# Reordering the first transfers of a hybrid attention and short-convolution step: a third of a weight piece and one tile part lead

### Which function is being tuned?

```python
h = rmsnorm(x, norm_g)
proj = h @ w_in
q, k, v, g_a, f_pre, cb, cc, ch, g_c = jnp.split(proj, SPLIT_POINTS, axis=-1)
q = rmsnorm(q.reshape(b, n, N_HEADS, HEAD_DIM), q_g)
k = rmsnorm(k.reshape(b, n, N_HEADS, HEAD_DIM), k_g)
logf = jax.nn.log_sigmoid((f_pre + b_f).astype(jnp.float32))
c = jnp.cumsum(logf, axis=1)
s = jnp.einsum('bqhd,bkhd->bhqk', q, k) * ATTN_SCALE
s = jnp.where(k_pos[None, :] <= q_pos[:, None], s + decay, NEG)   # decay: c_q - c_k
att = jnp.einsum('bhqk,bkhd->bqhd', softmax(s), v)
u = cc * ch
y = sum(conv_w[i] * u_pad[:, i:i + n] for i in range(CONV_W))
z = cb * y
mix = jnp.concatenate([rmsnorm(att, att_g) * jax.nn.silu(g_a),
                       rmsnorm(z, conv_g) * jax.nn.silu(g_c)], axis=-1)
out = x + mix @ w_out
```

### What was edited?

The first weight piece is transferred in two parts, of 320 and of 712 columns, with a semaphore of its own for the first. Tile 0's first part goes between them. The own rows `xo` move from behind piece 3 to behind piece 5, and the token rows and the two constants from between pieces 4 to 6 to behind piece 7. ScalarE, VectorE and TensorE take their work in an order that fits: the own square before the last split, the own sum after piece 5 instead of piece 3, the own root behind the first token square, the own normalisation in one piece behind the last low half. The warm-up of TensorE has 14 products instead of 12.

```diff
--- before.py
+++ after.py
@@ -66,7 +66,7 @@
 W_FIRST = CHUNKS[0][1]
 
 HALVES = [(slice(0, HD), slice(HD, P)), (slice(HD, P), slice(0, HD))]
-WARM = 12
+WARM = 14
 QUAD = 32
 MASKS = P + NS + P
 RAW = 3
@@ -221,6 +221,7 @@
         small_loaded = sem("small_loaded")
         x_first_loaded = [sem("x_first_loaded_0"), sem("x_first_loaded_1")]
         x_loaded = [sem("x_loaded_0"), sem("x_loaded_1")]
+        w_first_loaded = sem("w_first_loaded")
         xt_loaded = sem("xt_loaded")
         xo_loaded = sem("xo_loaded")
         raw_loaded = [sem(f"raw_loaded_{i}") for i in range(RAW)]
@@ -418,10 +419,10 @@
                     sp.wait_ge(x_squared, p)
                 sp.dma_start(xt[0:rows(t), :], x_rows[t * P:(t + 1) * P, :] if t < PB else x_sample_rows).then_inc(xt_loaded, 16)
 
-            def load_w(k):
+            def load_w(k, c0=0, c1=KVF):
                 if k >= RAW:
                     sp.wait_ge(w_low_made, k - RAW + 1)
-                sp.dma_start(w_raw[:, k % RAW, :], w_kvf[:, k, :]).then_inc(raw_loaded[k % RAW], 16)
+                sp.dma_start(w_raw[:, k % RAW, c0:c1], w_kvf[:, k, c0:c1]).then_inc(raw_loaded[k % RAW] if c1 == KVF else w_first_loaded, 16)
 
             def load_block(b):
                 i = slot(b)
@@ -436,22 +437,23 @@
                 sp.dma_start(block(b), w_blocks[b]).then_inc(block_loaded[i], 16)
 
             sp.dma_start(small_f[:, :], small).then_inc(small_loaded, 16)
-            load_w(0)
+            load_w(0, 0, W_FIRST)
             load_x_part(0, 0, XK, x_first_loaded[0])
+            load_w(0, W_FIRST, KVF)
             load_x_part(1, 0, XK, x_first_loaded[1])
             load_w(1)
             load_x_part(0, XK, KD, x_loaded[0])
             load_w(2)
             load_x_part(1, XK, KD, x_loaded[1])
             load_w(3)
+            load_w(4)
+            load_w(5)
             sp.dma_start(xo[:, :, :], x_own).then_inc(xo_loaded, 16)
-            load_w(4)
+            load_w(6)
+            load_w(7)
+            load_xt(0)
             sp.dma_start(squares_f[:, :], squares).then_inc(consts_loaded, 16)
             sp.dma_start(masks_f[:, :], masks).then_inc(consts_loaded, 16)
-            load_w(5)
-            load_xt(0)
-            load_w(6)
-            load_w(7)
             load_block(0)
             load_x(2)
             load_xt(1)
@@ -519,7 +521,10 @@
                 act.copy(x_view(p)[:, 0:XK, 0, :], x_raw(p)[:, 0:XK, :]).then_inc(x_first_high, 1)
 
             def w_high(k, c0=0, c1=KVF):
-                act.wait_ge(raw_loaded[k % RAW], 16 * (k // RAW + 1))
+                if c1 == KVF:
+                    act.wait_ge(raw_loaded[k % RAW], 16 * (k // RAW + 1))
+                else:
+                    act.wait_ge(w_first_loaded, 16)
                 act.activation(w_hi[:, k, c0:c1], w_raw[:, k % RAW, c0:c1], ACT.Copy, scale=gx[:, k:k + 1]).then_inc(
                     w_high_made if c1 == KVF else w_first_high, 1)
 
@@ -608,16 +613,14 @@
             x_high(0)
             w_high(2)
             x_high(1)
-            w_high(3)
+            for k in range(3, KD - 1):
+                w_high(k)
             act.wait_ge(xo_loaded, 16)
             act.activation(own_sq, xo[:, :, :], ACT.Square).then_inc(own_squared, 1)
-            w_high(4)
-            w_high(5)
+            w_high(KD - 1)
+            tok(0)
             act.wait_ge(own_summed, 1)
             act.activation(r_own[:, :], ps[:, 6, 0:OC], ACT.Sqrt, scale=1.0 / DM, bias=eps_c[:, :]).then_inc(own_rooted, 1)
-            tok(0)
-            for k in range(6, KD):
-                w_high(k)
             tok(1)
             square_a(0)
             square_b(0)
@@ -899,13 +902,12 @@
                     dve.tensor_tensor(z[:, j, :], got, y_cv[:, :], ALU.mult).then_inc(block_taken, 1)
                     dve.wait_ge(block_taken, b + 1)
 
-            def own_norm(k0, k1):
-
-                for k in range(k0, k1):
+            def own_norm():
+
+                for k in range(KD):
                     ins = dve.scalar_tensor_tensor(out=ho[:, k, :], in0=xo[:, k, :], scalar=gx[:, k:k + 1], in1=r_own[:, :],
                                                    op0=ALU.mult, op1=ALU.mult)
-                if k1 == KD:
-                    ins.then_inc(own_normed, 1)
+                ins.then_inc(own_normed, 1)
 
             def q_norm():
 
@@ -935,15 +937,12 @@
 
             link(dve.tensor_scalar(gq_new[:, :], gq[:, :], HD ** -0.5, None, ALU.mult))
             dve.tensor_tensor(gq_prompt[:, :], gq_new[:, :], gk[:, :], ALU.mult)
-            for k in range(4, 6):
+            for k in range(4, KD):
                 w_lower(k)
+            tok(0)
             dve.wait_ge(own_rooted, 1)
             link(dve.reciprocal(r_own[:, :], r_own[:, :]))
-            own_norm(0, 3)
-            w_lower(6)
-            own_norm(3, KD)
-            w_lower(7)
-            tok(0)
+            own_norm()
             tok(1)
             dve.wait_ge(consts_loaded, 32)
             dve.tensor_copy(ident_b[:, :], ident)
@@ -1246,7 +1245,7 @@
                         m = chunk(p, c, k)
                         if k == KD - 1:
                             m.then_inc(chunk_made, 1)
-                if k == 3:
+                if k == 5:
 
                     pe.wait_ge(own_folded, 3)
                     pe.matmul(ps[:, 6, 0:OC], ones_f[:, :], own_sq[:, 0, :], start=True, stop=True).then_inc(own_summed, 1)
```

### Where does the old version spend its time?

How to read it: one execution, slowest core, us unless ns; L and a number is a source line. 1 busy time by engine, 2 the same in 40 slices (tenths; PEclk the granted TensorE clock), 3 DMA queues, 4 the chain that set the end, 5 groups by cost and what they waited for, 6 DMA issues and landing times.

```text
span 236.2 us, 3819 instructions; the slowest of 8 cores (228.5 to 236.2 us)
## 1 busy us (share of the span) xinstructions
PE 218.8 (93%) x1521; PEld 205.5 (87%) x1521; DVE 119.1 (50%) x280; ACT 93.6 (40%) x181; POOL 13.4 (6%) x29
## 2 busy tenths in 40 slices
PE   8499899999999999999999999997578789999994
PEld 8398899999999999999999999995146578889994
DVE  0374847367331696423435402146256997675243
ACT  2464628576333322363322323066224244333310
POOL 3004100000000000000000020030000000001014
PEclk9889999999999999999999999999659999999999
DMA  5999864899986063456263222239998000100002
GB/s 102 289 286 303 249 224 71 340 244 371 288 287 192 3 210 107 142 208 200 39 232 111 93 87 73 76 91 271 306 341 284 3 0 0 56 36 0 0 3 97
DMA packets 12946, 37.27 MB, mean 158 GB/s; under 512 B 1728, under 2 KB 3904, under 8 KB 12800
## 3 DMA queue, kind: packets, MB, share of 16 engines
q1 hardware_dynamic: 12928, 37.02, 49.9%
HBM read 35.65 MB, written 1.37 MB: 157 GB/s over the span
## 4 chain that ended last, share of the span: by engine, by line
PE 63%; DMA 19%; DVE 9%; ACT 4%; issue 2%; POOL 2%; SPq 1%; POOLq 0%; ACTq 0%
PE ps L1215 13%; PE ps L1158 9%; PE ps L1160 9%; PE ps L1159 9%; DMA xr<-in_x_tiles 6%; PE ps L1422 6%; PE ps L1407 6%; DMA ckt<-in_cached_kt 5%; DMA xt<-in_x_rows 4%; DMA xo<-in_x_own 4%; PE ps L1371 2%; PE ps L1324 2%; POOL scratch L776 2%; PE ps L1355 1%; PE ps L1357 1%
## 5 line engine op out<-in xcount | busy, mean ns | idle before, releaser
L1158 PE MATMUL ps<-w_hi,xh 128*128 128x320 f32 (+1 forms) x192 | 64.0, 333 | 3.5 <-DVE xh L816 2.9
L1159 PE MATMUL ps<-w_lo,xh 128*128 128x320 f32 (+1 forms) x192 | 61.9, 323 | 0.0
L1160 PE MATMUL ps<-w_hi,xh 128*128 128x320 f32 (+1 forms) x192 | 61.9, 322 | 0.0
L1158 PEld LDWEIGHTS ps<-w_hi,xh 128*128 128x128 f32 x192 | 36.6, 191 | 4.2 <-issue 3.2
L1159 PEld LDWEIGHTS ps<-w_lo,xh 128*128 128x128 f32 x192 | 36.7, 191 | 0.0
L1160 PEld LDWEIGHTS ps<-w_hi,xh 128*128 128x128 f32 x192 | 36.6, 191 | 0.0
L1215 PE MATMUL ps<-ho,ring 128*128 128x138 f32 (+1 forms) x240 | 30.4, 281 | 0.0
L1215 PEld LDWEIGHTS ps<-ho,ring 128*128 128x128 f32 x240 | 29.6, 190 | 0.0
L1215 PE MATMUL ps<-ho,w_raw 128*128 128x138 f32 (+1 forms) x144 | 18.5, 282 | 0.0
L821 DVE SCALAR_TENSOR_TENSOR w_lo<-w_raw,small_f,w_hi 128x1032 fp32r<-128x1032 f32 (+2 forms) x9 | 10.6, 1175 | 15.3 <-ACT w_hi L523 15.2
L1215 PEld LDWEIGHTS ps<-ho,w_raw 128*128 128x128 f32 x144 | 18.0, 190 | 0.0
(11 more groups left out here) (197 smaller groups left out, 300.5 us busy)
## 6 DMA issues: line engine op xcount, KB each, us to landing
ring<-in_w_blocks SPq DMA_DIRECT2D x20, 512.0 KB, 5.6
w_raw<-in_w_blocks SPq DMA_DIRECT2D x12, 512.0 KB, 4.5
w_raw<-in_w_kvf SPq DMA_DIRECT2D x8, 516.0 KB, 7.4
xt<-in_x_rows SPq DMA_DIRECT2D x8, 512.0 KB, 5.2
xr<-in_x_tiles SPq DMA_DIRECT2D x6, 512.0 KB, 5.2
ckt<-in_cached_kt SPq DMA_DIRECT2D x2, 1024.0 KB, 10.8
cv<-in_cached_v SPq DMA_DIRECT2D x1, 2048.0 KB, 19.1
xr<-in_x_tiles SPq DMA_DIRECT2D x2, 384.0 KB, 9.1
```

Source lines behind the costliest of these rows:

```text
L1158: pe.matmul(out, a_hi, b_hi_, start=first, stop=False)
L1159: pe.matmul(out, a_hi, b_lo_, start=False, stop=False)
L1160: return pe.matmul(out, a_lo, b_hi_, start=False, stop=last)
```

### What were the times without the change?

| | |
|---|---|
| time before, median of 3 runs | 237.09 us (237.01 to 237.87) |
| profiled execution, its own time | 238.07 us |
| span of its slowest core (core 6) | 236.2 us |
| spans of the eight cores | 228.5 to 236.2 us |
| PE busy in the span | 218.8 us (93%) |
| DVE, ACT, POOL busy | 119.1, 93.6, 13.4 us |
| chain that ended last, by engine | PE 63%, DMA 19%, DVE 9%, ACT 4% |
| of it `DMA xr<-in_x_tiles`, `DMA xo<-in_x_own` | 6%, 4% |

### What did the forecast say?

The prediction took the slowest core's wait for first operands as the bound, with TensorE nearly dense afterwards. Gains of 1.5 to 2 us less about 0.3 us gave 235.4 us, range 232.5 to 238.3.

### What happened to the run time?

Change in run time: +9.7%.

| | before | after |
|---|---|---|
| time, median | 237.48 us | 260.05 us (258.54 to 260.75) |
| ratio | | 1.0965 (95%: 1.0893 to 1.1038), slower |
| spans of the cores that keep their clock (profiled execution) | 228.5 to 236.2 us | 228.1 to 240.9 us |
| spans of the cores that do not | none | 250.8 and 256.8 us |

In some executions of this program one or more pairs of cores are held at a granted TensorE clock of 0.81 for most of the span, and the time is 15 to 27 us longer; this happened in all executions of the column after, in 8 of the 10 of the changed kernel in all, and in 2 of the 33 of the kernel before (one of the two, of 258.02 us, known by its time alone). So there are two questions: what the change costs on cores that keep their clock, and whether the change brings the cores to 0.81.

The account below looks back on a forecast made before the run.

Parts of the forecast that it names:

- The first product about 2 us earlier: At the front, 360 KB instead of 716 KB lie before the tile part's landing, so TensorE's first product starts about 2 us earlier.
- The second column group about 1 us earlier, at 10.1: At the front, TensorE's second column group starts at 10.1 instead of 11.1 us, its weights still needing ScalarE and VectorE after landing.
- Part of the stretch at half clock behind the warm-up may go, worth 0.5 to 1 us: Behind the warm-up, the gap shrinks and two extra products fill some; part of the half-speed stretch may go, worth 0.5 to 1 us.
- The own rows: the square near 23, the sum near 28, at a cost of up to 1 us: Transfer behind piece 5: square near 23, sum near 28 (wanted near 27), rows near 33 us; costs up to 1 us.
- The other side that was named: Token rows behind all weights delay the own root and next tile's split; TensorE stalls 2 to 3 us, end about 238.5 us.

### Why was the prediction wrong?

The forecast was 235.4 us; the kernel took 260.05 against 237.48. The main cause is the delay of the own rows' sum: their square now stands on ScalarE behind the split of weight piece 6, and TensorE stops for the sum, up to 3.7 us in the middle of the dense stage. In executions in which every core keeps its clock the change took 242.4 us against 237.6, a loss of 4.8 us where a gain of 1.7 was forecast, and 2.4 of the 4.8 came back when the own rows alone were put back (239.98 us). The other 17 to 18 us of the measured difference (260.05 less 242.4) are cores held at a granted clock of 0.81. They came in 7 of 7 executions when the own rows alone were moved, and in none of the 11 of the kernel before beside them on the same chip.

- **The whole on cores that keep their clock.** By what was undone or done alone, the 4.8 us are: the lead, which is the first piece cut in two with the tile part between and the longer warm-up, 0.9 (238.45 us alone); the late token rows and constants 1.5 (239.98 with the own rows back, less 238.45); the own rows 2.4 (242.4 less 239.98). The medians have their own spread of some tenths, the 242.4 is of two executions, and the own rows moved alone may cost more than 2.4, so the sizes are rough; but no part gained.
- **The first product about 2 us earlier.** Right in kind: 8.05 instead of 9.96 us on the cores shown, 7.7 instead of 9.1 in the mean of the eight cores.
- **The second column group about 1 us earlier, at 10.1.** Wrong, and it is the first step that failed. It started at 11.46 on the slowest core with its clock, and at 11.20 before; in the mean of the eight cores at 11.1, and at 10.3 before. The rest of piece 0 was taken to land soon behind the tile part; its split started at 9.1 us in the mean of the eight cores, later than the 8.4 at which the whole piece's second part was split before. By bytes alone, 716 KB lay up to its landing, as many as lay up to the tile part's before, and those were in for a split at 8.1 us in the mean. So the same bytes, with the piece cut in two, were ready about 1 us later. The trace of core 4 shows the last of them issued at 2.13 us instead of 1.65, behind one transfer more; whether that is all of it was not measured. On that core a stop of 2.0 us and one of 2.7 took the place of one of 4.3.
- **Part of the stretch at half clock behind the warm-up may go, worth 0.5 to 1 us.** It did not: from 10 to 15 us the granted clock was 0.50 to 0.69 on the cores after, and 0.50 to 0.81 before.
- **The own rows: the square near 23, the sum near 28, at a cost of up to 1 us.** The wait was named and mis-sized, and the sum that gave the forecast charged only 0.3 us for it; it cost 2.4. The square started at 24.3 to 28.6 us (before: 16.8 to 19.4) and the sum at 29.4 to 33.6. The prediction followed the transfer, and passed over ScalarE's program: the square stands behind the split of piece 6, whose transfer in turn is held until piece 3's buffer is free. Moving that one instruction ahead of the split alone took the wait to 0.6 us at most and the time to 240.37 us. The square then started at 24.6 us in the mean of the cores instead of 27.0, so the order of ScalarE is the larger part of the miss, and a transfer later than assumed the rest.
- **The other side that was named,** late token rows stalling TensorE near 34 to 38 us and 238.5 us in the end: it exists, at 1.5 us, with waits near 42 to 44 us, but it was not the largest.
- **What the prediction had no term for** is that the clock of the rest of the span can change. Held cores came as often as this: with the own rows alone moved, where TensorE waited 3.7 to 5.8 us on all cores, in 7 of 7 executions (262.33 us); with the change as it is, where it waited 1.3 to 3.7 us on most cores, in 8 of 10; with the change and TensorE kept busy through the wait by idle products, in 1 of 6; with the change and the square one place earlier, with the change and the own rows back, or with the lead alone, in none of 23; in the kernel before, in 2 of 33. That moving the own rows brings the held cores is shown by the 7 of 7 against none of 11 on one chip. That it is TensorE's stop, and not something else that moves with the own rows, is supported by the kernels without the stop and not shown: on the chip of the 23 the change itself had held cores in only 2 of 4, and the change was never run on the chip of the idle products. A core's own stop does not settle it either, since one core that was held had waited 1.6 us and kept its clock behind the wait, while others that had waited 2.9 to 5.8 us were not held. By what mechanism the cores are chosen, and why the kernel before and the one with idle products show one now and then, stays open.

What the half-speed stretch behind the stop costs is less sure. Working through it with idle products gave back 0.5 us only, but these products also made cores wait that had less to wait for: the sum stood at 33.5 us in the mean of the cores instead of 32.0.

### What carries over to other kernels?

When a transfer is moved, follow its consumer through the consumer's own instruction order: an engine that waits in order for something else in front costs as much as a later transfer. A wait in the middle of a dense stretch of TensorE is priced not by its length alone; look at the granted clock of every core for the whole rest of the span, and on a program of eight cores count executions, not only medians. And starting an engine earlier bought nothing here, because the second thing that it needs arrived no earlier than before.

### What did the runs show of the hardware?

Granted clock was found at three levels here: 1.00, 0.50 and 0.81. The 0.81 came on pairs of cores (0 and 1, 2 and 3, 4 and 5, 6 and 7). In the two profiled executions that show it, both cores of a pair dropped within a microsecond of each other, 5 to 9 us after the return to 1.00 from a half-speed stretch on at least one of them (between 41 and 47 us), and the clock was first back at 1.00 between 202 and 206 us, when TensorE's load had thinned out. In the change and in the kernel with the own rows alone moved, such cores ended at 251 to 262 us, the others at 228 to 245.

The Trainium skill ("TensorE: Matmul & The Clock Gate", Seeing it yourself) tells of a peak-current limiter that takes a whole die to 13/16 of the clock, 0.8125, once three of its cores run dense matmuls. The level agrees with the 0.81 here. Two things do not: here pairs of cores and not whole dies were held (cores 0 and 1 at 0.86 while 2 and 3 stood at 0.98 and 0.96), and 31 of 33 executions of the kernel before ran all eight cores densely without it.
